# A hybrid decoder step on eight cores: token rows loaded first, early copies moved from VectorE to ScalarE, and the down projection ended as tokens by features

## The chip, the cores and the metric

The kernel runs on the 8 NeuronCores of one Trainium2 chip at once. Each core has TensorE (PE in the profile; PEld is its weight load), VectorE (DVE), ScalarE (ACT), GpSimd (POOL) and SyncE (SP, which here only issues transfers). The time is device microseconds of the slowest core, the median of several runs; lower is better.

## What is computed

One inference step of a decoder layer on 256 new prompt tokens (with 16 meta tokens ahead of them) and on 8 running sequences of 8 tokens. All is in 32-bit floats. The model width D is 2048, the feed-forward width 8192.

```python
def trunk_layer(x, lw, mlstm_fn, conv_fn):
    z = rmsnorm(x, g_mix) @ w_in + b_in            # q, k, v, gates i and f, o, u, c, b, ga, gb
    h = mlstm_fn(q, k * M_DK ** -0.5, v, zi, log_sigmoid(zf))   # matrix memory, 4 heads of 256
    h_a = sigmoid(zo) * h
    y_b = zb * causal_conv(zc * zu, w_conv)
    merged = sigmoid(zga) * (h_a @ p_a) + sigmoid(zgb) * (y_b @ p_b)
    x = x + merged @ w_o
    u = relu(rmsnorm(x, g_ffn) @ w_up)
    x = x + (u * u) @ w_down
    return x                                       # then y = rmsnorm(x, g_final)
```

## The kernel before

Each core takes 42 tokens of its own (32 prompt tokens, 2 before them for the convolution, 8 of one sequence) through the whole layer. So every core reads all the weights, 260 MB, once from device memory: the weights stream past the tokens. The stream is cut into **steps** of 128 x 1024 weights (512 KB); there are 498. Steps belong to **strips** of 1024 output columns: q, u, eight short k strips mixed with c and b, then o, ga0, ga1, gb0, gb1, pb0, v, pb1, pa0, pa1, wo0, wo1, up0 to up7, and the down strips dn0 (64 steps), dn1 (32, two row blocks packed side by side, 512 columns), dn2 and dn3 (16 each, four packed, 256 columns).

Two steps make a **chunk** of 1 MB. SyncE loads chunks into a ring of 8 (`raw`); chunk n waits until TensorE has used up chunk n - 8. So transfers run ahead of TensorE by at most 16 steps, and SyncE's queue runs dry when TensorE falls further behind than the ring allows.

A matmul at full rate takes a rounded operand, so each step is split in two. ScalarE writes the rounded half (`w_high`, L573), VectorE subtracts it from the weights (`w_low`, L827), and TensorE multiplies both with the tokens, which are split in the same way: high and low tokens stand in 84 columns of the stationary operand, and the result of a strip is 84 rows by 1024 columns in two PSUM banks. At a strip's end ScalarE copies the first bank to `strip_rows` (L583 to 590) and VectorE the second (L841 to 846); then TensorE adds the high and the low rows and turns them to features by tokens with eight small products against a constant (the fold, L1292). Biases, gates and merging follow in that layout.

The mLSTM needs all 336 tokens (prompt and the eight sequences), not only the core's own. They are loaded as rows (`x_tok`, 2.75 MB) behind the fifth, sixth and seventh chunk. ScalarE sums their squares and scales them, TensorE turns them in 12 pieces of up to 128 x 512 (L1337), VectorE multiplies each piece by a weight while it moves it to `x_all_T` (L892), and from that come two gate rows (16 products, one per step at fixed places), running sums and maxima of the gates on VectorE (`rows`, `row_maxima`, `row_exponents`, L903 to 920), scores, probabilities, and 17 products with the tokens (`y_block`) that the v strip needs.

The order on each engine is written out by hand: every engine has a function `beside(t)` which says what stands beside step t, by tables such as `X_AT` (turning of tokens), `GATES_AT`, `AT`, `SCORES_AT`, `PROBS` and `Y0`. Splits run 4 steps ahead of TensorE (`WR`). An engine does its instructions in that order; one that waits holds up the splits behind it.

At the end each down strip is folded to features by tokens. dn0 to dn2 are added to `x_T` by VectorE (L1072), squared by ScalarE (L730), summed over blocks by VectorE (L1095) and over partitions by TensorE (`r3_sums`). dn3 is added in TensorE. From the sum come the mean, the root and three refining steps on 128 x 42 values, and VectorE scales the output in two halves of 128 x 336 (L1220), each followed by its store of 128 rows of 1344 bytes.

Of the kernel before, what the change touches and what calls it, by code (L numbers as in the profile page):

```python
# [24 lines left out]
P = 128  # L25
# [52 lines left out]
DN = [(0, SB), (SB, SB // 2), (SB + SB // 2, SB // 4), (SB + 3 * SB // 4, SB // 4)]  # L78
# [65 lines left out]
UNSPLIT = {g + LEAD: ("kv", c) for c, g in enumerate(KV_AT)}  # L144
STATE_CHUNK = START[ID["v"]] // CHUNK
CHUNKS = []
for _g in range(0, NSTEP, CHUNK):
    if _g in UNSPLIT:
        CHUNKS.append(UNSPLIT[_g])
    CHUNKS.append(("w", _g // CHUNK))  # L150
CHUNK_OF = {c: n for n, c in enumerate(CHUNKS)}
LAST = 3
# [17 lines left out]
def build(nc, w_stream, c_own, kv_w, x_own, x_all, vecs, gate_w, gate_b, m0, kv_b, c_state, consts, rconsts,  # L170
          y_out, cp_out, cs_out, m_out, z_out):
    with ExitStack() as ctx:
# [25 lines left out]
        sum3 = tile("x2_sq_sums", [P, len(DN) - 1, NT])  # L198
# [44 lines left out]
        with ExitStack() as gen:  # L243
# [13 lines left out]
            x2_sq = tile("x2_sq", [P, KD, NT], stack=gen)  # L257
# [25 lines left out]
        junk = xaT[:].rearrange("p k t -> p (k t)")[:, 0:D]  # L283


        landed = [sem(f"chunk_landed{s}") for s in range(RING)]
        last_landed = [sem(f"second_step_landed{c}") for c in range(LAST)]
# [16 lines left out]
                                                               "rows_ready", "row_exps_ready"))  # L304
        s_q, s_qh, s_ql, s_qv = (sem(n) for n in ("q_T_ready", "q_high", "q_low", "q_products"))
# [17 lines left out]
        s_x2, s_sq3, s_sum3, s_x2g = sem("x2"), sem("x2_sq"), sem("x2_sq_sums"), sem("x2_g")  # L323
        s_r3p, s_ms3, s_rt3, s_yo = (sem(n) for n in ("r3_product", "r3_mean_sq", "r3_root", "y_ready"))
# [1322 lines left out]
```

## Time and profile before

| what | value |
| --- | --- |
| median of 3 runs | 828.12 us (826.25 to 828.15) |
| the profiled execution, time | 829.91 us |
| its span on the slowest core (core 6) | 828.1 us |
| spans of the eight cores | 817.4 to 828.1 us |
| busy shares on core 6 | PE 86%, VectorE 80%, ScalarE 68%, GpSimd 11% |
| moved by DMA on core 6 | 271.31 MB, 328 GB/s on average |
| the chain that ended last, by engine | PE 40%, DMA 36%, VectorE 9%, ScalarE 6% |

The times of instructions below are of this one execution, whose own time lies 1.8 us above the median of the runs and as much above its span. Matmuls are pipelined and the ends that the profile gives them are modelled, so a busy TensorE need not be one at its limit. In the slices, each digit is the busy share of a fortieth of the span (20.7 us) in tenths.

### The profile page before, as it was taken

What the parts mean: (1) busy time and instruction counts of PE and PEld (TensorE: products, weight loads), DVE (VectorE), ACT (ScalarE), POOL (GpSimd) and SP (SyncE); (2) the same over time, 40 slices, a digit from 0 to 9 for tenths busy, and PEclk for the clock granted to TensorE, in tenths of its full rate; (3) what the DMA queues carried; (4) which work ended last, traced back from release to release, by engine and by line L of the source; (5) the groups of instructions that cost most, each with busy time, mean ns of one, the idle gap of its engine ahead of it and who ended that gap; (6) DMA issues with size and microseconds to landing.
All of it is one profiled execution on the core that took longest, in us unless ns stands there. A gap on an engine that the chain in (4) does not pass through costs nothing.

```text
span 828.1 us, 12144 instructions; the slowest of 8 cores (817.4 to 828.1 us)
## 1 busy us (share of the span) xinstructions
PE 712.3 (86%) x3178; PEld 436.8 (53%) x3178; DVE 660.6 (80%) x683; ACT 564.9 (68%) x630; POOL 89.4 (11%) x85
## 2 busy tenths in 40 slices
PE   3688999998998999798889989889977787787786
PEld 1344766654665788464455545545534333353575
DVE  2669798888778999999787777778877777887876
ACT  4578686776776778477666666668756666676664
POOL 1001004000000131300000101117121000000000
PEclk9979699997898999799999999999999999999998
DMA  8999999999899899999999999999999999999993
GB/s 271 316 350 346 337 336 327 342 346 344 276 303 344 281 335 343 345 339 332 343 344 339 331 341 347 337 330 343 342 316 334 336 347 341 339 337 340 343 331 134
DMA packets 39181, 271.31 MB, mean 328 GB/s; under 512 B 4481, under 2 KB 5025, under 8 KB 6998
## 3 DMA queue, kind: packets, MB, share of 16 engines
q1 hardware_dynamic: 38168, 267.70, 95.6%
q0 software_dynamic: 480, 2.35, 0.8%
q10 hardware_dynamic: 472, 0.51, 0.3%
q8 instruction: 32, 0.52, 0.3%
q14 instruction: 29, 0.24, 0.1%
HBM read 268.98 MB, written 1.55 MB: 327 GB/s over the span
## 4 chain that ended last, share of the span: by engine, by line
PE 40%; DMA 36%; DVE 9%; ACT 6%; issue 6%; POOL 2%; SPq 1%; DVEq 0%; ACTq 0%; POOLq 0%
PE ps L1226 39%; DMA raw<-in_w_stream 34%; DVE w_low L827 7%; ACT w_high L573 5%; POOL v_by_sequence L517 2%; DMA raw<-in_kv_w 2%; PE ps L1337 1%; SPq L372 0%; ACT x_all_T L607 0%; SPq L382 0%; POOL merged L494 0%; DVE x_T L1072 0%; DVE z_c L1045 0%; ACT L676 0%; PE ps L1415 0%
## 5 line engine op out<-in xcount | busy, mean ns | idle before, releaser
L827 DVE TENSOR_TENSOR w_low<-raw,w_high 128x1024 fp32r<-128x1024 f32 x499 | 603.7, 1248 | 145.2 <-ACT w_high L573 140.1
L573 ACT ACTIVATE w_high<-raw 128x1024 fp32r<-128x1024 f32 x497 | 501.7, 1050 | 206.0 <-DMA raw<-in_w_stream 111.6
L1226 PE MATMUL ps<-w_high,x_own_high_low 128*84 128x512 f32 x544 | 194.7, 441 | 20.6 <-ACT w_high L573 19.3
L1226 PE MATMUL ps<-w_low,x_own_high_low 128*84 128x512 f32 x544 | 185.1, 423 | 22.2 <-DVE w_low L827 20.9
L1226 PEld LDWEIGHTS ps<-w_low,x_own_high_low 128*84 128x84 f32 x544 | 80.9, 162 | 95.7 <-issue 69.9
L1226 PEld LDWEIGHTS ps<-w_high,x_own_high_low 128*84 128x84 f32 x544 | 80.4, 162 | 74.2 <-issue 51.5
L1226 PE MATMUL ps<-w_low,u_high_low 128*84 128x512 f32 (+1 forms) x320 | 87.1, 369 | 31.9 <-DVE w_low L827 31.4
L1226 PE MATMUL ps<-w_high,u_high_low 128*84 128x512 f32 (+1 forms) x320 | 85.4, 364 | 5.5 <-ACT w_high L573 5.2
L1226 PEld LDWEIGHTS ps<-w_low,u_high_low 128*84 128x84 f32 x320 | 41.6, 153 | 72.7 <-issue 70.7
L1226 PEld LDWEIGHTS ps<-consts,strip_rows 84*128 84x128 f32 (+1 forms) x544 | 70.1, 202 | 4.8 <-issue 1.0
L1226 PE MATMUL ps<-consts,strip_rows 84*128 84x42 f32 (+1 forms) x544 | 68.1, 288 | 0.2 <-ACT strip_rows L590 0.2
L1226 PEld LDWEIGHTS ps<-w_high,u_high_low 128*84 128x84 f32 x320 | 44.6, 153 | 29.6 <-issue 19.0
L1226 PE MATMUL ps<-raw,x_all_T 128*128 128x384 f32 (+1 forms) x96 | 35.5, 508 | 0.4 <-DMA raw<-in_kv_w 0.4
L523 POOL TENSOR_TENSOR u_sq<-u_relu 128x336 f32<-128x336 f32 x8 | 12.4, 1549 | 159.5 <-ACT u_relu L718 159.5
L1226 PE MATMUL ps<-w_low,merged_high_low 128*84 128x512 f32 x64 | 21.0, 409 | 6.4 <-DVE w_low L827 6.2
L1226 PEld LDWEIGHTS ps<-raw,x_all_T 128*128 128x128 f32 (+1 forms) x96 | 18.0, 189 | 13.3 <-issue 5.9
L466 POOL TENSOR_TENSOR y_T_high_low<-y_g,y_T_high_low 128x480 fp32r<-128x480 f32 (+1 forms) x6 | 13.0, 2164 | 109.4 <-ACT y_T_high_low L668 109.4
L1226 PE MATMUL ps<-w_high,merged_high_low 128*84 128x512 f32 x64 | 20.2, 397 | 0.4 <-ACT w_high L573 0.3
L537 POOL TENSOR_TENSOR x_g<-x_T,vecs 128x336 f32<-128x336 f32 (+2 forms) x3 | 1.5, 514 | 169.8 <-DVE x_T L1072 169.8
L517 POOL TENSOR_SCALAR v_by_sequence<-v_tok,consts 80x129 f32<-80x129 f32 x8 | 18.6, 2344 | 6.2 <-ACT v_tok L643 6.2
L1226 PEld LDWEIGHTS ps<-w_low,merged_high_low 128*84 128x84 f32 x64 | 7.7, 151 | 18.5 <-issue 17.4
L1226 PE MATMUL ps<-w_low,h_a_high_low 128*84 128x512 f32 x32 | 11.5, 445 | 3.7 <-DVE w_low L827 3.7
(263 smaller groups left out, 442.0 us busy)
## 6 DMA issues: line engine op xcount, KB each, us to landing
raw<-in_w_stream SPq DMA_DIRECT2D x245, 1024.0 KB, 16.7
raw<-in_kv_w SPq DMA_DIRECT2D x8, 384.0 KB, 13.3
raw<-in_w_stream SPq DMA_DIRECT2D x6, 512.0 KB, 18.8
x_tok<-in_x_all SPq DMA_DIRECT2D x2, 1024.0 KB, 25.2
C_state<-in_c_state POOLq DMA_DIRECT2D x1, 1032.0 KB, 12.7
c_sample_out<-C_state POOLq DMA_DIRECT2D x1, 1032.0 KB, 13.1
raw<-in_c_own SPq DMA_DIRECT2D x1, 1024.0 KB, 9.0
x_tok<-in_x_all SPq DMA_DIRECT2D x1, 640.0 KB, 33.4
```

The lines of the kernel that those rows point to most:

```text
L466: g.tensor_tensor(yT_hl[:, 3 * b:3 * b + nb, :, NQ:Q2], yg[:, b % 2, 0:nb], yT_hl[:, 3 * b:3 * b + nb, :, 0:NQ].bitcast(F32), ALU.subtract ...
L517: g.tensor_scalar(vblk[:, i], vtok[0:nk, 2], con[0:nk, K_GRP + i:K_GRP + i + 1], None, ALU.mult).then_inc(s_vb, 1)
L523: g.tensor_tensor(u2[:, s % 2], ur[:, s % 2], ur[:, s % 2], ALU.mult).then_inc(s_u2, 1)
L537: g.tensor_tensor(xg[:, k], xT[:, k], per_block(vec[:, V_FIN + k0:V_FIN + k0 + nk], nk, NT), ALU.mult) \
L573: a.activation(wh[:, g % WR], raw[:, n % RING, g % CHUNK], ACT.Copy).then_inc(high_done, 1)
L827: v.tensor_tensor(wl[:, n % RING, g % CHUNK, c], raw[:, n % RING, g % CHUNK, c], wh[:, g % WR, c].bitcast(F32), ALU.subtract).then_inc(low ...
L1226: return nc.tensor.matmul(out, lhsT, rhs, start=start, stop=stop, skip_group_check=True)
L1337: ins = pe.transpose(M[b % 2][:, P * k:P * k + nk], xtok[0:nk, n, P * (4 * q + k):P * (4 * q + k + 1)], ident[0:nk, 0:nk])
```

## The change

Four things change together.

- **Loads.** The token rows are loaded right behind the first chunk. `X_AT`, `GATES_AT` and all that follows from them move to earlier steps: the 12 pieces are turned beside steps 11 to 33 (before 20 to 52), the gate products stand beside 38 to 75 (before 58 to 96), the scores beside 101 to 123 (before 117 to 137), the products with the tokens beside 136 to 168 (before 147 to 179). Steps between the parts of the softmax grow.
- **VectorE's copies.** For the 17 strips ahead of pb0 (`WHOLE`) ScalarE copies both PSUM banks with one instruction of 84 x 1024, and VectorE none. ScalarE also moves the 12 turned pieces to `x_all_T`, in four instructions each, as its scale is one value per partition, and adds the biases of the gate rows.
- **Gate rows.** Of their arithmetic VectorE keeps three places, some steps apart; GpSimd takes the subtractions and the row of maxima that is stored.
- **The end.** The down strips aren't folded. TensorE turns the residual `x_T` to tokens by features in PSUM and adds the high and low rows of the strip on top with one product (`x2`). ScalarE squares and sums along the row in one instruction, VectorE multiplies by `g_final`, which TensorE and ScalarE spread over 42 rows beside the early steps of dn0. Mean, root and refining are on 42 x 1 values. VectorE scales columns 0 to 1279 of the output and ScalarE the rest; they are stored as 42 tokens times 5 and 3 pieces of 1 KB.

The eight products `v_by_sequence` on GpSimd take another form of instruction, and the bookkeeping of chunks is rewritten; the order of chunks, their sizes and the last six steps' single landings stay.

```diff
-DN = [(0, SB), (SB, SB // 2), (SB + SB // 2, SB // 4), (SB + 3 * SB // 4, SB // 4)]
+X2 = [("dn0", 0, HALF, 0, "M0"), ("dn0", HALF, HALF, HALF, "M1"), ("dn1", 0, HALF, SW, "F0"),
+      ("dn2", 0, HALF // 2, SW + HALF, "F1"), ("dn3", 0, HALF // 2, SW + HALF + HALF // 2, "F0")]
+YW = 256
+Y_PARTS = [("dve", 0, 5 * YW), ("act", 5 * YW, D)]
-X_SQ, SQE = 8, 3
+X_SQ, SQE = 1, 2
-X_AT = [START[ID["k00"]] + (2 * b - 12 if b < 6 else 4 * (b - 6)) for b in range(len(XB))]
-GATES_AT = [START[ID["b"]] + (3 * k if k < 8 else 8 + 2 * k) for k in range(KD)]
+X_AT = [11 + 2 * b for b in range(len(XB))]
+GATES_AT = [38 + 5 * k // 2 for k in range(KD)]
-ROWS = GATES_END + 6
-AT = ROWS + 9
-SCORES_AT = [AT + 6 + 4 * k // 3 for k in range(KD)]
-PROBS = SCORES_AT[-1] + 2
-Y0, YE = PROBS + 8, 2
+AT = GATES_END + 18
+SCORES_AT = [AT + 8 + 3 * k // 2 for k in range(KD)]
+PROBS = SCORES_AT[-1] + 3
+Y0 = PROBS + 10
+Y_AT = [Y0 + 2 * k for k in range(KD + 1)]
+WHOLE = range(ID["pb0"])
...
             for n in range(len(CHUNKS)):
                 load(n)
-                if n in X_ALL_AFTER:
-                    k = X_ALL_AFTER.index(n)
-                    k0, nk = KEYS[k]
-                    sp.dma_start(xtok[0:nk, k], x_all[k0:k0 + nk, :]).then_inc(s_xall[k], 16)
+                if n == 0:
+                    for k, (k0, nk) in enumerate(KEYS):
+                        sp.dma_start(xtok[0:nk, k], x_all[k0:k0 + nk, :]).then_inc(s_xall[k], 16)
...
+            pool.wait_ge(s_brow, 1)
+            g.tensor_tensor(arow[:], ig, brow[:], ALU.subtract).then_inc(s_arow, 1)
+            pool.wait_ge(s_mx, 1)
+            g.tensor_tensor(dec5[:], m0e[:], mx5[:], ALU.subtract).then_inc(s_row, 1)
+            g.tensor_tensor(e1[:, 0:TP], arow[:, 0:TP], mx5[:, 0:1].to_broadcast([HR, TP]), ALU.subtract).then_inc(s_row, 1)
+            g.tensor_tensor(samples(e1), samples(arow), mx5[:, 1:].unsqueeze(2).to_broadcast([HR, NB, DS]),
+                            ALU.subtract).then_inc(s_row, 1)
...
                 n = min(P * BLOCKS[i], HALF)
                 out, src = z84[0:m, i % 2, 0:n], SLOT[PLACE[i]][0:m, 0, 0:n]
+                if i in WHOLE:
+                    out, src = z84[0:m, i % 2], SLOT[PLACE[i]][0:m].rearrange("p b n -> p (b n)")
...
+            def x_all_T(b):
+                n, q = XB[b]
+                k0, nk = KEYS[n]
+                act.wait_ge(s_xtr, b + 1)
...
+                for k in range(4):
+                    ins = a.activation(xaT[:, 4 * q + k, k0:k0 + nk], M[b % 2][:, P * k:P * k + nk], ACT.Copy,
+                                       scale=vec[:, V_MIX + 4 * q + k:V_MIX + 4 * q + k + 1])
+                ins.then_inc(s_xaT, 1)
...
+            def square(r):
+                name, c0, n, at, bank = X2[r]
+                act.wait_ge(s_x2, r + 1)
+                if r > 0:
+                    act.wait_ge(s_sq3, r)
+                a.activation(junk2[:, 0:n], x2_at[bank][0:NT, 0:n], ACT.Square, accum_out=ss2[:, r:r + 1]).then_inc(s_sq3, 1)
...
-                if NAMES[i] in PACKED:
+                if NAMES[i] in PACKED or i in WHOLE:
                     return
...
-                v.tensor_tensor(xaT[:, 4 * q:4 * q + 4, k0:k0 + nk], src,
-                                per_block(vec[:, V_MIX + 4 * q:V_MIX + 4 * q + 4], 4, nk), ALU.mult).then_inc(s_xaT, 1)
...
+            def x2_g(r):
+                name, c0, n, at, bank = X2[r]
+                if r == 0:
+                    dve.wait_ge(s_gbc, len(GB_AT))
+                dve.wait_ge(s_sq3, r + 1)
+                v.tensor_tensor(x2g[:, at:at + n], x2_at[bank][0:NT, 0:n], g_bc[:, at:at + n], ALU.mult).then_inc(s_x2g, 1)
...
+            def x2(r):
...
+                for b in range(n // P):
+                    product(out[:, P * b:P * (b + 1)], xT[:, at // P + b], ident, b == 0, False)
+                wait_evacuated(pe, i, c0 // HALF)
+                ins = product(out, con[0:M2, K_S84:K_S84 + NT], z84[0:M2, i % 2, c0:c0 + n], False, True)
+                ins.then_inc(s_x2, 1)
```

How the instructions stand now is shown at three places. The first is ScalarE beside steps 12 to 15, around the end of the strip q. Before (L573 is the rounding of a step, L607 sums squares of token rows, L585 copies the strip's first bank):

```order
L607 ACTIVATE x_all_T,sum_sq<-x_tok 128x2048
L573 ACTIVATE w_high<-raw 128x1024 x3
L607 ACTIVATE x_all_T,sum_sq<-x_tok 80x2048
L573 ACTIVATE w_high<-raw 128x1024
L585 ACTIVATE strip_rows<-ps,r_cols 84x512
```

And now (L616 rounds, L662 moves a turned piece, L629 copies the strip, L675 scales the next token rows):

```order
L616 ACTIVATE w_high<-raw 128x1024 x5
L662 ACTIVATE x_all_T<-ps,vecs 128x128 x4
L616 ACTIVATE w_high<-raw 128x1024
L629 ACTIVATE strip_rows<-ps,r_cols 84x1024
L675 ACTIVATE x_tok<-x_tok,r_cols 128x2048
```

The squares have moved ahead, the strip's copy is twice as wide, and the first turned piece is moved here, on ScalarE.

The second is VectorE at the gate rows, which stand beside steps 102 to 104 before. Before (y_g holds the forget gates, L827 is the low half of a step):

```order
L827 TENSOR_TENSOR w_low<-raw,w_high 128x1024 x3
L906 SCALAR_TENSOR_TENSOR y_g<-y_g,e_row 5x336
L907 SCALAR_TENSOR_TENSOR b_row<-gate_b,y_g 5x336
L908 TENSOR_TENSOR a_row<-y_g,b_row 5x336
L827 TENSOR_TENSOR w_low<-raw,w_high 128x1024
L911 TENSOR_REDUCE max_row<-a_row 5x1
L912 TENSOR_REDUCE max_row<-a_row 5x8
L913 TENSOR_TENSOR max_row<-max_row,m_row 5x9
```

And now, beside steps 82 to 85 (L986 adds the bias of the strip b):

```order
L975 SCALAR_TENSOR_TENSOR b_row<-gate_b,y_g 5x336
L911 TENSOR_TENSOR w_low<-raw,w_high 128x1024
L986 TENSOR_TENSOR z_b<-ps,vecs 128x336
L911 TENSOR_TENSOR w_low<-raw,w_high 128x1024 x2
L979 TENSOR_REDUCE max_row<-a_row 5x1
L980 TENSOR_REDUCE max_row<-a_row 5x8
L981 TENSOR_TENSOR max_row<-max_row,m_row 5x9
```

Three steps now lie between the running sum and the maxima, and the five operations behind the maxima are gone from VectorE. Ahead of the maxima VectorE waits for `a_row` from GpSimd.

The third is the end of TensorE's program. Before, behind the last products with the weights:

```order
L1226 MATMUL ps<-w_high,u_high_low 84x256 x2
L1226 MATMUL ps<-w_low,u_high_low 84x256 x2
L1226 MATMUL ps<-x_T,consts 128x42 x2
L1226 MATMUL ps<-consts,strip_rows 128x42 x2
L1226 MATMUL ps<-x_sq,ones 128x42 x2
```

And now:

```order
L1276 MATMUL ps<-w_high,u_high_low 84x256 x2
L1276 MATMUL ps<-w_low,u_high_low 84x256 x2
L1276 MATMUL ps<-consts,x_T 42x128 x2
L1276 MATMUL ps<-strip_rows,consts 42x256
L188 UNCONDITIONAL_BRANCH
```

The fold is one product instead of two, and the sum over partitions is gone.

## Rows read from the trace of the kernel before

**Rows 1.** The page, first line and part 2 (40 slices of the span).

```profile
span 828.1 us, 12144 instructions; the slowest of 8 cores (817.4 to 828.1 us)
DVE  2669798888778999999787777778877777887876
ACT  4578686776776778477666666668756666676664
GB/s 271 316 350 346 337 336 327 342 346 344 276 303 344 281 335 343 345 339 332 343 344 339 331 341 347 337 330 343 342 316 334 336 347 341 339 337 340 343 331 134
```

**Rows 2.** Spans and mean granted TensorE clock by core.

```profile
core 2: 820.7 us, clock 0.960
```

**Rows 3.** Busy us by engine, 190:290 us, cores 0, 1, 2, 6 in turn.

```profile
core 0: us, PE busy (x) PEld busy (x) DVE busy (x) ACT busy (x) POOL busy (x), PEclk, DMA share, GB/s
190.00:290.00 100.00, 92.90 (x432) 60.79 (x432) 84.77 (x126) 69.56 (x80) 7.58 (x4) 0.90 0.98 324
...
190.00:290.00 100.00, 92.99 (x466) 63.17 (x467) 88.78 (x129) 74.60 (x87) 11.68 (x5) 0.97 1.00 346
...
190.00:290.00 100.00, 93.25 (x470) 63.34 (x471) 90.17 (x130) 74.95 (x87) 10.89 (x5) 0.97 0.99 340
...
190.00:290.00 100.00, 92.03 (x416) 58.41 (x415) 83.08 (x124) 70.89 (x82) 3.62 (x3) 0.90 0.92 309
```

**Rows 4.** VectorE groups by form, core 6: count, busy us, mean ns, idle.

```profile
L827 DVE TENSOR_TENSOR w_low<-raw,w_high 128x1024 fp32r<-128x1024 f32 x497 | 602.5, 1250 | 145.2 <-ACT w_high L573 140.1 <-DVE x_T L1072 1.3 <-DVE merged L1056 0.5
L846 DVE COPY strip_rows<-ps 84x512 f32<-84x512 f32 x15 | 10.2, 680 | 0.0
L841 DVE TENSOR_SCALAR strip_rows<-ps,r_cols 84x512 f32<-84x512 f32 x9 | 6.6, 739 | 0.0
L892 DVE TENSOR_TENSOR x_all_T<-ps,vecs 128x512 f32<-128x512 f32 x8 | 5.4, 678 | 0.7 <-PE ps L1337 0.7
L892 DVE TENSOR_TENSOR x_all_T<-ps,vecs 128x320 f32<-128x320 f32 x4 | 1.9, 482 | 0.0
```

**Rows 5.** ScalarE groups by form, core 6, whole span.

```profile
L573 ACT ACTIVATE w_high<-raw 128x1024 fp32r<-128x1024 f32 x497 | 501.7, 1050 | 206.0 <-DMA raw<-in_w_stream 111.6 <-PE ps L1226 91.8 <-ACT u_relu L718 1.3
L585 ACT ACTIVATE strip_rows<-ps,r_cols 84x512 f32<-84x512 f32 x9 | 6.1, 681 | 4.9 <-PE ps L1226 4.9
L654 ACT ACTIVATE r_T_s<-ps 128x64 f32<-128x64 f32 x8 | 1.8, 219 | 0.0
```

**Rows 6.** Timeline, core 6: start us, us, instruction [idle before it <-releaser].

```profile
194.98 0.85 DVE L907 TENSOR_TENSOR_SCAN b_row<-gate_b,y_g 5x336 f32<-5x336 f32 x1
195.11 0.62 PE L1226 MATMUL ps<-w_high,x_own_high_low 128*84 128x512 f32 x2
198.38 0.92 PE L1226 MATMUL ps<-w_low,x_own_high_low 128*84 128x512 f32 x2 [2.64 <-DVE w_low L827]
199.10 1.05 PE L1226 MATMUL ps<-w_high,x_own_high_low 128*84 128x512 f32 x2
```

**Rows 7.** Timeline, core 6, beside a long GpSimd operation.

```profile
335.75 9.38 DVE L827 TENSOR_TENSOR w_low<-raw,w_high 128x1024 fp32r<-128x1024 f32 x4 [0.27 <-ACT w_high L573]
338.31 5.73 POOL L487 TENSOR_TENSOR C_state<-C_state,decay_bc 128x1032 f32<-128x1032 f32 x2
```

**Rows 8.** Timeline, core 6: a VectorE scaling from SBUF to SBUF.

```profile
262.86 0.36 DVE L998 TENSOR_SCALAR probs<-probs,cols 128x272 f32<-128x272 f32 x1
```

**Rows 9.** Timeline, core 6, the last 18 us.

```profile
810.39 0.39 PE L1226 MATMUL ps<-x_sq_sums,ones 128*128 128x42 f32 x2 [0.76 <-DVE x_sq_sums L1095]
819.48 0.41 PE L1226 MATMUL ps<-w_low,u_high_low 128*84 128x256 f32 x2
820.05 0.38 ACT L590 ACTIVATE strip_rows<-ps 84x256 f32<-84x256 f32 x1 [2.24 <-PE ps L1226]
824.81 0.93 DVE L1220 TENSOR_TENSOR x_g<-x_g,r_bc 128x336 f32<-128x336 f32 x2 [0.17 <-DVE r_bc L867]
825.39 0.82 SPq L386 DMA_DIRECT2D y_out<-x_g  x2
```

More of the change, by code:

```diff
@@ L143, with chunks @@
 LEAD = 2
[L144 to L152, printed above, removed]
+OWN_AT = START[ID["v"]]
+def chunks():
+    out, g, kv = [], 0, 0
+    while g < NSTEP:
+        while kv < NKV and KV_AT[kv] + LEAD < g + CHUNK:
+            out.append(("kv", kv, 0))
+            kv += 1
+        end = OWN_AT if g < OWN_AT else OWN_AT + DB if g == OWN_AT else NSTEP
+        n = min(CHUNK, end - g)
+        out.append(("own" if g == OWN_AT else "w", g, n))
+        g += n
+    return out
+CHUNKS = chunks()
+CHUNK_OF = {g: (n, g - g0) for n, (kind, g0, size) in enumerate(CHUNKS) if kind != "kv" for g in range(g0, g0 + size)}
+KV_CHUNK = [n for n, c in enumerate(CHUNKS) if c[0] == "kv"]
+SINGLE = [g for g in range(NSTEP - 6, NSTEP) if CHUNK_OF[g][1] > 0]
 RING = 8
@@ L342, in with_r1, with wait_evacuated, strip_free @@
             return name in ("q", "u", "c", "b", "o") or name[0:2] in ("ga", "gb")
+        def wait_evacuated(engine, i, bank):
+            if bank == 0 or i in WHOLE:
+                engine.wait_ge(evac_a, i + 1)
+            else:
+                engine.wait_ge(evac_d, i + 1 - len(WHOLE))
+        def strip_free(engine, i):
+            if i >= 2 and NAMES[i - 2][0:2] != "dn":
+                engine.wait_ge(folded, i - 1)
+            elif i >= 2:
+                engine.wait_ge(s_x2, max(r for r in range(len(X2)) if X2[r][0] == NAMES[i - 2]) + 1)
         def rows_of(name):
             return Q2 if name == "v" else M2
-        X_ALL_AFTER = [4, 5, 6]
-        Y_PARTS = [(0, KD // 2), (KD // 2, KD)]
+        GB_AT = [START[ID["dn0"]] + 8 + 4 * q for q in range(D // HALF)]
         CR = [("p", d, 0, 1) for d in range(DB)]
@@ L793, in beside @@
                     root2()
+                for q in range(len(GB_AT)):
+                    if t == GB_AT[q] + 2:
+                        g_final_rows(q)
             x_own_high(0)
@@ L1472, in _ @@
                 for i in range(NS - 1):
-                    if g == END[i] + 3:
+                    if g == END[i] + 3 and NAMES[i][0:2] != "dn":
                         fold(i)
+                for r in range(len(X2) - 1):
+                    if g == END[ID[X2[r][0]]] + 3:
+                        x2(r)
                 if g == OWN_R:
@@ L1502, in _ @@
                     r2_sums()
-                for s in range(len(DN) - 1):
-                    if g == END[ID[f"dn{s}"]] + 8:
-                        r3_sums(s)
-            fold(NS - 1)
-            r3_sums(len(DN) - 1)
+                for q in range(len(GB_AT)):
+                    if g == GB_AT[q]:
+                        g_final_product(q)
+            x2(len(X2) - 1)
 _PROGRAM = {}
@@ L1564 @@
                "w_o": np.asarray(w_o)[0], "w_up": np.asarray(w_up)[0], "w_down": np.asarray(w_down)[0]}
-    w_stream = np.empty((NSTEP // CHUNK - 1, P, CHUNK, SW), np.float32)
-    own = START[ID["v"]], START[ID["v"]] + DB
-    for g, (i, k) in enumerate(STEPS[0:own[0]] + STEPS[own[1]:]):
+    w_stream = np.empty(((NSTEP - DB) * P, SW), np.float32)
+    for g, (i, k) in enumerate(STEPS):
+        n, j = CHUNK_OF[g]
+        kind, g0, size = CHUNKS[n]
+        if kind == "own":
+            continue
+        row = g0 - (DB if g0 > OWN_AT else 0)
+        block = w_stream[row * P:(row + size) * P].reshape(P, size, SW)[:, j]
         name, w, r0, c0, _ = STRIPS[i]
```

339 lines of the change are left out of this document (167 added, 172 removed).

## The prediction, made before the changed kernel ran

> **What bounds the kernel now.** I read the page's slices first, then the spans by core, then the busy times of the stretch in which the cores differ, and last the instructions in it.
>
> The slices of transferred data [rows 1] stand at 330 to 346 GB/s almost everywhere. So the stream of weights is the bound, and an engine's time counts only where TensorE falls further behind than the ring of 16 steps, because SyncE's queue then runs dry. The slices show such a place: 276, 303 and 281 GB/s in slices 11, 12 and 14, about 207 to 290 us. VectorE is the crowded engine ahead of it: 9, 7, 9, 8, 8, 8 and 8 tenths busy in slices 4 to 10, 62 to 207 us, where ScalarE has 8, 6, 7, 7, 6, 7 and 6.
>
> The spans say what this costs. Core 6 sets the time with 828.1 us; core 2 needs 820.7 [rows 2]. Between 190 and 290 us core 2 moves 340 GB/s, core 6 only 309, with a DMA share of 0.92 [rows 3]. That is 31 GB/s x 100 us = 3.1 MB, or 3.1 MB / 340 GB/s = 9.1 us of stream. The spans differ by 7.4 us, so core 6 wins some 2 us back later. Core 0 has the same weakness (324 GB/s), and its neighbour core 1 is faster than all (346). The two together move 670, nearly the 680 of two undisturbed cores, so I don't take core 1's 817.4 us as a floor for all: it gained what core 0 left. Core 2 is the floor that I use.
>
> Why core 6 starves stands in the timeline [rows 6]. At 195 us VectorE is in the gate rows (the running sum, L907), TensorE then waits 2.64 us for a `w_low`, and the next pair of matmuls takes 1.05 us where one at 195.11 us took 0.62. The granted clock of the stretch agrees: 0.90 on cores 0 and 6, 0.97 on cores 1 and 2 [rows 3]; the slow pairs run at the lower of the two levels (1.2 against 2.4 GHz). So a short wait for VectorE is followed by slow matmuls, and these push TensorE beyond the ring. A core that escapes the slow spell doesn't starve.
>
> **The change part by part.**
>
> *VectorE's copies.* Ahead of pb0 VectorE loses 17 copies of a second bank and 12 turned pieces. By the rows of the same form [rows 4]: 9 x 0.739 + 8 x 0.680 = 12.1 us and 5.4 + 1.9 = 7.3 us. With the row operations that go to GpSimd that is about 20 us. Its own step needs 1.25 us [rows 4], and the stream delivers one in 0.524 MB / 0.340 = 1.54 us, so in the first 300 us (some 195 steps) VectorE has about 57 us for everything else; the change returns a third of it. The gate rows no longer stand in one block either: three steps lie between the running sum and the maxima.
>
> *ScalarE's new work.* Each copy becomes 84 x 1024 instead of 84 x 512. The short form takes 0.681 us [rows 5]; doubling gives at most 0.68 more, and the slope of L573 (1.05 us for 1024 columns) some 0.4. I take 0.5: 17 x 0.5 = 8.5 us. The 12 pieces become 48 instructions of 128 x 128 or less. Between the 128 x 64 form, 0.219 us, and the 512 form, 0.681 us [rows 5], a straight line gives 0.285 at 128: 13.7 us. The bounds are 48 x 0.219 = 10.5 and 48 x 0.681 = 32.7. Together 22 us, 19 to 41. ScalarE is 4 to 8 tenths busy in its first five slices [rows 1], 104 us with 30 tenths of 20.7 us busy, so about 40 us are free there (a slice digit is rounded down, so less than that). Of the new work some 16 us (the pieces and the copies of q and the first short strips) fall there, and the rest is spread. So I cost it at nothing. The cover is ScalarE's slack; without it each us is a us by which TensorE lags, and only beyond 16 steps does it reach the stream.
>
> *The order of loads.* The bytes are the same. The 2.75 MB of token rows now stand ahead of the second chunk, so that arrives 2.75 / 0.340 = 8.1 us later, and TensorE waits there with nothing to do, where before it waited behind chunks 5 to 7. The stream doesn't stop, and the ring is empty at that point, so TensorE need only keep the stream's pace afterwards: 0 us. The gate products now end at step 75 instead of 96, when the strips k are still running.
>
> *GpSimd's rows.* Six operations of 5 x 336 or less move to GpSimd. VectorE waits for `a_row`, with the splits of later steps queued behind, and TensorE waits for those. The waiting is covered by three steps, 4.6 us of stream. One row speaks against moving work there: beside a long GpSimd operation four `w_low` took 9.38 us, 2.35 each instead of 1.25 [rows 7]. If this holds for small rows too, each us on GpSimd costs VectorE up to a us; from the running sum's 0.85 us [rows 6] as nearest row, taken once to three times for the three of them that have most of a row, that is 2.6 to 7.7 us of VectorE in about eight steps. I take the low end, because they are plain subtractions; eight steps have 8 x 0.29 = 2.3 us of room for it, so it is covered but for 0.3 us. The Trainium skill, "SBUF — State Buffer", section "SBUF: two separate sides", says that a VectorE operation with two SBUF inputs and a GpSimd operation that reads SBUF exclude each other for a whole instruction; the 2.35 us agree, and by that rule the rows moved to GpSimd are no free work. That outcome is the first rival.
>
> *The starving itself.* VectorE's relief of 20 us ahead of 190 us, and the gate rows' three places, take away the wait of 2.64 us. Then core 6 has what core 2 has: 828.1 - 820.7 = -7.4 us. What is late next is the stream.
>
> *The end.* TensorE's wait for the block sums and its product (0.76 + 0.39 us [rows 9]) go; VectorE gets `x2_g` and the squares' small operations in those steps instead: -0.5, between -1.2 and 0. Behind the last weights product (819.48 + 0.41 = 819.89 us [rows 9]) 8.2 us of span are left before. There one product of TensorE falls out, 0.4 to 0.8 us. VectorE's last scaling grows: two of 336 columns took 0.93 together, so the first store could start after 0.46 us [rows 9]; now 1280 columns stand ahead of it. A scaling from SBUF to SBUF took 0.36 us for 272 columns [rows 8], so 1280 take 0.36 x 1280 / 272 = 1.7 us, or by the slope of `w_low` (1.25 us for 1024) 1.56. ScalarE's 768 columns run beside it. The refining on 42 x 1 instead of 128 x 42 saves little per instruction, 0.1 to 0.3 in all. The stores go out from 42 partitions instead of 128, in pieces of 1 KB instead of 1.3 KB; no row before shows that form, and the nearest is the store of [rows 9] of the same bytes, so nothing, with 1 us either way. Sum: -0.6 + 1.15 - 0.2 = +0.3, bounds -1.0 to +1.5. The Trainium skill, "VectorE: DVE Perf Modes", section "Mode 2×_2P — use both read ports for one tensor", lets a scaling of this kind with one tensor run at two results per cycle; by that the 1280 columns take about 0.8 us and the sum is -0.5, but the row of 272 columns shows no such speed, so I stay with it.
>
> Total: -7.4 - 0.5 + 0.3 = -7.6 us on the profiled execution, a span of 820.5. Its own time is 829.91, so 822.3; against the median, 1.8 us lower, 820.5. Eight cores rarely all meet the best case, and the slowest counts, so I add half a us: **821.0 us**.
>
> **The rivals.**
>
> *A: a wait comes back at the new gate rows.* VectorE waits for GpSimd's `a_row`, or both slow each other as in [rows 7], and TensorE again waits more than 2 us, with slow pairs after it. For it: the 2.6 to 7.7 us above; against it: three steps between, and a less crowded VectorE. If about one core in eight loses half of the 9.1 us, the time is 821 + 4.6 = 826.
>
> *B, slower: ScalarE becomes the bound early.* It does its work in order, so 48 small instructions, squares and scalings of token rows stand ahead of the splits of steps 11 to 42. At 0.681 us each the pieces take 32.7 us, and the pairs after the wait for the second chunk may run at 1.05 us. 16 steps of ring hold 24.6 us; the extra work must exceed ScalarE's slack (1.54 - 1.05 = 0.49 us per step x 30 = 15 us) by that before the stream stops. It decides from about 40 us of extra work, and then each us counts on all cores. The pieces' 32.7 us and slow pairs in some 21 steps (two pairs each, 2 x 0.43 x 21 = 18 us) make 51, 11 above that point: 832. Against it: the row of 0.219 us.
>
> *C: the floor lies lower.* If undisturbed cores all run like core 1 (its 346 GB/s was no loan), or the end is shorter by a few us, the time falls to 821 - 5 = 816. For it: the span of 817.4; against it: the sum of 670 for the pair.
>
> *D: nothing of it is felt*, since other stretches starve core 6 again (316 GB/s in slice 30) or the slow matmuls come back at other places: the same time as A, counted with it.
>
> **How the numbers follow.** Forecast 0.62 (821.0, its own spread 818.5 to 824), A and D 0.15 (826), B 0.08 (832), C 0.15 (816). The range takes in C and most of A's near side: 815 to 827.5. About 0.3% (2.5 us) is what a measurement of this kernel can tell from no change, so faster means below 825.6 and slower above 830.6: faster 0.62 + 0.15 = 0.77, the same 0.15, slower 0.08.
>
> **What would show it.** Right: 190 to 290 us at about 340 GB/s on every core and a DMA share near 1.00; eight spans within some 3 us of each other, near 820; no wait of TensorE above 1 us for `w_low` at the gate rows, and no slow pairs there; L662 near 0.29 us; the wide copy near 1.1 to 1.2; VectorE's 1280 columns at 1.5 to 1.7 us and about 8.5 us from the last weights product to the end. Wrong: one core above 824 with a stretch below 320 GB/s (A, and the timeline there names the wait), a stream that stops before 100 us with ScalarE busy throughout (B), or all spans below 818 (C).

## The result: 0.8% slower, and the profile after

The changed kernel takes 834.74 us (median of 4 runs, 832.66 to 849.64), the kernel before 827.2 on the same chip: ratio 1.0077, 95% interval 1.0051 to 1.0103. The forecast was 821.0, faster. One of the four, 849.64, had a disturbed die and is left out of the ratio; the median of the other three is 833.65.

The profiled execution took 832.66 us. Page of the changed kernel, first line and three lines of part 2 (core 0, against core 6 in [rows 1]):

```profile
span 831.1 us, 12185 instructions; the slowest of 8 cores (825.7 to 831.1 us)
...
DVE  2566678798787998899887778769967777787775
ACT  3798877877767786577675666657747766676664
...
GB/s 241 341 347 337 283 330 325 331 331 341 315 335 317 337 345 340 345 332 339 343 345 320 344 344 343 331 341 343 342 301 327 343 344 344 330 338 342 346 331 102
```

VectorE is relieved as planned: 6, 6 and 7 tenths in slices 4 to 6, where it had 9, 7 and 9. ScalarE went up to 7, 9, 8 and 8 in slices 2 to 5 (5, 7, 8 and 6 before). The transfer rate is lower in slices 5 to 10, and higher in 11, 12 and 14, where core 6 starved before. The spans are close together, as the forecast wanted, but at 826 to 831 us, not at 820: their mean rose from 822.2 to 827.8 us. By stretch (busy us by engine, granted clock, DMA share, GB/s; cores 2 and 6, which stand for all):

```profile
core 2: us, PE busy (x) PEld busy (x) DVE busy (x) ACT busy (x) POOL busy (x), PEclk, DMA share, GB/s
100.00:190.00 90.00, 87.15 (x429) 53.83 (x428) 72.46 (x63) 71.05 (x89) 23.55 (x21) 0.98 0.99 327
190.00:290.00 100.00, 93.08 (x477) 64.61 (x475) 87.68 (x120) 75.07 (x85) 4.79 (x4) 0.98 0.99 329
...
100.00:190.00 90.00, 86.62 (x433) 53.06 (x431) 71.53 (x63) 70.90 (x88) 23.56 (x21) 1.00 0.99 331
190.00:290.00 100.00, 92.36 (x467) 63.30 (x468) 87.45 (x119) 75.11 (x84) 4.72 (x3) 0.98 0.98 328
```

In the second stretch the cores had 309 (core 6) to 346 GB/s (core 1) before [rows 3], and 329 in the mean of the eight; now all have 328 to 331, and 330 in the mean. The rate was lost in the first stretch: 337 to 341 before, 327 to 332 now. Core 2 before:

```profile
100.00:190.00 90.00, 87.45 (x437) 54.35 (x435) 78.98 (x79) 70.53 (x86) 16.46 (x13) 1.00 1.00 340
```

The clock shows that the gate rows were cured: 0.97 to 0.98 in the second stretch, where cores 0 and 6 had 0.90. Something else holds all cores back by the same amount from 100 us on (cores 0, 6 and 7, at 321 to 329 GB/s, from 50 us).

The transfers show what. DMA issues of core 2 in 100 to 190 us: transfer, count, KB each, median us from issue to landing, first the kernel before, then the changed one:

```profile
raw<-in_w_stream SPq DMA_DIRECT2D x30, 1024.0 KB, 15.9
```

```profile
raw<-in_w_stream SPq DMA_DIRECT2D x29, 1024.0 KB, 8.3
```

A chunk takes 1.05 MB / 340 GB/s = 3.1 us of stream. Before, it was issued five chunks ahead of its landing; now less than three. SyncE's queue is nearly empty, as TensorE gives ring slots back late. My reading, which the experiments test, is that TensorE is late since ScalarE is. ScalarE of core 2, changed kernel, beside steps 14 to 17 (start us, us, instruction):

```profile
50.69 1.13 ACT L662 ACTIVATE x_all_T<-ps,vecs 128x128 f32<-128x128 f32 x4
51.69 1.07 ACT L616 ACTIVATE w_high<-raw 128x1024 fp32r<-128x1024 f32 x1
52.64 1.11 ACT L629 ACTIVATE strip_rows<-ps,r_cols 84x1024 f32<-84x1024 f32 x1
53.64 2.01 ACT L675 ACTIVATE x_tok<-x_tok,r_cols 128x2048 f32<-128x2048 f32 x1
55.53 1.06 ACT L616 ACTIVATE w_high<-raw 128x1024 fp32r<-128x1024 f32 x1
56.47 1.13 ACT L662 ACTIVATE x_all_T<-ps,vecs 128x128 f32<-128x128 f32 x4
57.48 2.02 ACT L616 ACTIVATE w_high<-raw 128x1024 fp32r<-128x1024 f32 x2
```

There is no idle time in it. Two splits (2.0 us) and one piece (1.0 us) fill 3.0 of the 3.08 us that the stream takes for two steps; the strip's copy and the scaling of token rows (1.0 and 2.0 us) have no room at all.

### The profile page after: what moved, and what is told of

Its sections match the earlier page's. It is cut to its first block, busy times and chain, and to the rows that moved or that the text cites. A ratio compares the mean times of both kernels' runs of the same rounds, so it can differ in the third digit from the quotient of the medians.

```text
span 831.1 us, 12185 instructions; the slowest of 8 cores (825.7 to 831.1 us)
## 1 busy us (share of the span) xinstructions
PE 708.3 (85%) x3206; PEld 435.4 (52%) x3206; DVE 643.5 (77%) x645; ACT 584.1 (70%) x689; POOL 86.6 (10%) x88
## 4 chain that ended last, share of the span: by engine, by line
DMA 39%; PE 34%; DVE 9%; ACT 9%; issue 6%; POOL 2%; SPq 0%; ACTq 0%; DVEq 0%; POOLq 0%
DMA raw<-in_w_stream 39%; PE ps L1276 34%; DVE w_low L911 7%; ACT w_high L616 7%; ACT x_all_T L662 1%; ACT x_all_T L651 0%; ACT strip_rows L629 0%; PE ps L1408 0%; DVE x_all_T L1135 0%; SPq L417 0%; POOL merged L541 0%; POOL a_row L489 0%; POOL e_row L492 0%; POOL z_b L502 0%; DVE z_c L1105 0%
## 5 line engine op out<-in xcount | busy, mean ns | idle before, releaser
L616 ACT ACTIVATE w_high<-raw 128x1024 fp32r<-128x1024 f32 x497 | 502.7, 1053 | 191.8 <-DMA raw<-in_w_stream 119.6
L1276 PE MATMUL ps<-w_high,x_own_high_low 128*84 128x512 f32 x544 | 192.1, 436 | 22.9 <-ACT w_high L616 22.8
L1276 PE MATMUL ps<-w_low,x_own_high_low 128*84 128x512 f32 x544 | 181.7, 416 | 22.1 <-DVE w_low L911 21.6
L1276 PEld LDWEIGHTS ps<-consts,strip_rows 84*128 84x128 f32 (+1 forms) x512 | 65.7, 201 | 3.9 <-issue 0.2
L1276 PE MATMUL ps<-consts,strip_rows 84*128 84x42 f32 (+1 forms) x512 | 63.7, 287 | 0.0
L571 POOL TENSOR_TENSOR u_sq<-u_relu 128x336 f32<-128x336 f32 x8 | 12.6, 1574 | 172.6 <-ACT u_relu L782 172.6
L513 POOL TENSOR_TENSOR y_T_high_low<-y_g,y_T_high_low 128x480 fp32r<-128x480 f32 (+1 forms) x6 | 11.3, 1884 | 106.4 <-ACT y_T_high_low L732 106.4
L634 ACT ACTIVATE strip_rows<-ps 84x1024 f32<-84x1024 f32 (+3 forms) x19 | 14.2, 748 | 7.4 <-PE ps L1276 7.4
L1276 PE MATMUL ps<-x_g,x_tok 128*128 128x128 f32 (+1 forms) x96 | 15.1, 295 | 2.4 <-DVE w_inter_bc L1070 2.4
L1408 PE MATMUL ps<-consts,x_tok 128*128 128x128 f32 (+1 forms) x48 | 8.0, 296 | 10.1 <-ACT x_all_T L662 7.3
```

The source lines that it names most:

```text
L513: g.tensor_tensor(yT_hl[:, 3 * b:3 * b + nb, :, NQ:Q2], yg[:, b % 2, 0:nb], yT_hl[:, 3 * b:3 * b + nb, :, 0:NQ].bitcast(F32), ALU.subtract ...
L571: g.tensor_tensor(u2[:, s % 2], ur[:, s % 2], ur[:, s % 2], ALU.mult).then_inc(s_u2, 1)
L616: a.activation(wh[:, g % WR], raw[:, n % RING, j], ACT.Copy).then_inc(high_done, 1)
L634: ins = a.activation(out, src, ACT.Copy)
L1276: return nc.tensor.matmul(out, lhsT, rhs, start=start, stop=stop, skip_group_check=True)
L1408: ins = pe.transpose(M[b % 2][:, P * k:P * k + nk], xtok[0:nk, n, P * (4 * q + k):P * (4 * q + k + 1)], ident[0:nk, 0:nk])
```

## The experiments

They ran in three series, on chips (1, 2 and 13 on record) whose transfers are slower: about 335 GB/s, and the kernel before takes 839 to 840 us in each. So they are compared by their ratio to the kernel before in the same series, and the changed kernel was run again. Expected times in us are those of the first chip (before 827, changed 835). As a measure of how late TensorE is I use the end of step 54 (last product with `w_low` of that step, median of the eight cores in the one profiled execution of each run). It scatters: `e6_store`, which is the changed kernel in all but its stores, has 123.4 us where the changed kernel itself has 121.8. Theory S: ScalarE is too full in steps 11 to 42. Theory L: the early loads and the early side products themselves are to blame.

**The pieces back on VectorE** (`e1_pieces`).

```diff
 # ScalarE, beside(t)
-                for b in range(len(XB)):
-                    if t == X_AT[b] + 3:
-                        x_all_T(b)
...
 # VectorE, beside(t)
+                for b in range(len(XB)):
+                    if t == X_AT[b] + 1:
+                        x_all_T(b)
```

> Only the 12 turned pieces go back to VectorE (12 instructions there instead of 48 on ScalarE); loads, times, whole copies, gate rows and the end stay as changed. Theory S (ScalarE is too full in steps 11 to 42, so TensorE falls more than a ring behind and, being busy all the time until 290 us, can't catch up): ScalarE loses 13 us of work, the last product of step 54 comes at about 111 us instead of 119.6, the stretch 100 to 290 us moves 338 to 340 GB/s instead of 329, and the median falls by 6 to 8 us, to about 827. Theory L (the early loads and the earlier side products are to blame: ScalarE stands idle for the second chunk and TensorE has more to do early): step 54 stays at 118 to 120 us and the median at 833 to 835.

Measured: ratio 0.9998 (0.9980 to 1.0016), step 54 at 113.5 us. Core 2 by stretch, and its transfers in 100 to 190 us:

```profile
core 2: us, PE busy (x) PEld busy (x) DVE busy (x) ACT busy (x) POOL busy (x), PEclk, DMA share, GB/s
100.00:190.00 90.00, 86.00 (x418) 53.99 (x417) 73.28 (x74) 69.66 (x86) 23.54 (x21) 0.96 1.00 333
190.00:290.00 100.00, 95.15 (x482) 66.39 (x482) 85.64 (x109) 74.66 (x84) 9.09 (x4) 0.97 1.00 335
```

```profile
raw<-in_w_stream SPq DMA_DIRECT2D x28, 1024.0 KB, 16.3
```

The stream is full (DMA share 1.00) and the queue deep again. The whole loss is gone with 48 instructions of ScalarE; early loads, early products, gate rows on GpSimd and the new end are all still there. L falls as a cause by itself.

**The strips' copies cut in two again** (`e2_copies`).

```diff
-WHOLE = range(ID["pb0"])
+WHOLE = range(0)
```

> Only the copies of the 17 strips are cut in two again (ScalarE first bank, VectorE second). Theory S: ScalarE loses 17 x 0.45 = 7.6 us, some 4 of it before step 54, so step 54 comes some 3 to 4 us earlier and the median falls by 2 to 4 us, to about 831. Theory L: no change, 833 to 835.

Measured: ratio 1.0029 (1.0009 to 1.0050), step 54 at 120.3 us. The ratio lies between those of the kernel before and of the changed kernel (1.0052 below, 1.0067 in `e6_store`), as S expects, but its interval overlaps both intervals of the latter; the lag shrinks by 1.5 us only (121.8 below), less than S expects and no more than the measure scatters.

**Loads and places of the token work as before** (`e4_times`).

```diff
-X_SQ, SQE = 1, 2
+X_SQ, SQE = 8, 3
-X_AT = [11 + 2 * b for b in range(len(XB))]
+X_AT = [START[ID["k00"]] + (2 * b - 12 if b < 6 else 4 * (b - 6)) for b in range(len(XB))]
...
-                if n == 0:
-                    for k, (k0, nk) in enumerate(KEYS):
+                if n in (4, 5, 6):
+                    k0, nk = KEYS[n - 4]
...
```

The places of the gate products, scores and products with the tokens, and of GpSimd's rows, change with them.

> Only the order of loads and the places of the token work go back (token rows behind chunks 5 to 7, pieces at steps 20 to 52, gate products to step 96); pieces and whole copies stay on ScalarE, the gate rows stay split over VectorE and GpSimd, whose block of rows moves behind its y products so that it can't hold them up. Theory S: ScalarE has the same work, only the last six pieces lie 4 steps apart instead of 2, so about half of the loss comes back: step 54 at 114 to 116 us and a median of 829 to 831. Theory L: step 54 at 111 us, a median of 826 to 828.

Measured: ratio 1.0019 (0.9996 to 1.0043), step 54 at 114.5 us. The lag is where S put it, the ratio between L's (0.999 to 1.001) and S's (1.002 to 1.005), nearer to S's. So the same ScalarE work does little harm where it is spread to step 52; whether any, the interval, which holds 1, leaves open. That isn't because ScalarE idles less: it waits 10.7 us for chunks there (three waits, core 2), where the changed kernel waits 6.3.

**The changed kernel again, on a slower chip** (`e7_after_again`).

> The changed kernel itself, unaltered, beside the two below on one chip. All theories: a ratio to the kernel before of 1.006 to 1.009 as in the first measurement (1.0077), step 54 ending at about 120 us, 327 to 331 GB/s in 100 to 290 us.

Measured: ratio 1.0052 (1.0017 to 1.0087), step 54 at 121.8 us, core 2 at 326 and 325 GB/s in the two stretches, 8.8 us from issue to landing. The loss is there on this chip too; that it is smaller isn't clear of the intervals.

**Half of the pieces back** (`e8_half`).

```diff
 # ScalarE
-                for b in range(len(XB)):
+                for b in range(1, len(XB), 2):
...
 # VectorE
+                for b in range(0, len(XB), 2):
+                    if t == X_AT[b] + 1:
+                        x_all_T(b)
...
```

> Of the 12 turned pieces the even ones go back to VectorE, the odd ones stay on ScalarE (24 instructions, about 6.6 us of ScalarE instead of 13). If the time is lost in proportion to ScalarE's extra work: ratio 1.003 to 1.005 and step 54 at 116 us. If there is a point below which the ring of 16 steps hides it: ratio 0.999 to 1.002, the stretch 100 to 290 us at the rate of the rest.

Measured: ratio 0.9995 (0.9962 to 1.0027), step 54 at 116.7 us. The lag is halved as in the first case, though not evenly: cores 2, 4 and 6 end step 54 at 120 to 123 us, the others at 115 to 117. The time is as in the second case. The interval of the ratio just reaches half of the loss (1.0026); the mean of the eight spans, 834.6 us over the runs, does not (before 834.4, changed 838.6, half of the way 836.5). So there is a point below which the ring hides the lag. Core 2 here has 8.4 us from issue to landing, as little as the changed kernel: a short time alone is no loss yet.

**Idle work on ScalarE, once and twice** (`e9_idle_work`, `e11_idle_double`). Pieces on VectorE, and in their old places ScalarE copies into a spare tile:

```diff
+            def idle_copies():
+                for k in range(4):
...
+                    a.activation(spare[:, k % 2], ident, ACT.Copy, scale=vec[:, V_MIX + k:V_MIX + k + 1])
...
-                        x_all_T(b)
+                        idle_copies()
```

> As the run with the pieces on VectorE, but ScalarE does 48 idle copies of 128 x 128, four at each place where the pieces stood, into a spare tile that nobody reads. Theory S (ScalarE's time is what is short, whatever the work is for): the loss is back, ratio 1.005 to 1.008, step 54 within 3 us of the changed kernel's. Rival W (TensorE is held up because it waits for ScalarE to empty the two PSUM banks of the turned pieces): nothing comes back, ratio 0.998 to 1.001, step 54 as with the pieces on VectorE.

> The run with idle copies on ScalarE, doubled: pieces on VectorE, and 96 idle copies of 128 x 128 on ScalarE at the places of the pieces, some 28 us of its time. Theory S with a knee (the ring hides a lag until about 119 us at step 54, then every us costs a us): step 54 at 126 to 128 us, below 325 GB/s in 100 to 190 us, ratio 1.007 to 1.013. If ScalarE's time isn't what was short: ratio below 1.003.

Measured, 48 copies: step 54 at 119.8 us, 6.3 later than without them and 2.0 short of the changed kernel; ratio 0.9991 (0.9954 to 1.0028). The lag is back and the time is not: on the time alone this run spoke for W. The mean span is half back (836.3 us, where 834.4 is before and 838.6 changed). 96 copies settled that ScalarE's time alone can do it: step 54 at 133.9 us, ratio 1.018 (1.0144 to 1.0216; three runs), more than S expected. Their cost by form, and core 2's first stretch:

```profile
L676 ACT ACTIVATE spare<-consts,vecs 128x128 f32<-128x128 f32 x96 | 29.2, 387 | 0.0
```

```profile
100.00:190.00 90.00, 87.70 (x419) 55.48 (x418) 67.65 (x59) 73.80 (x102) 13.13 (x12) 0.93 0.88 290
```

Work that nobody waits for, on ScalarE alone, starves the stream. What part W has at 48 pieces is not shown. In the changed kernel TensorE did wait for the emptying of pieces; with 48 idle copies it waited for `w_low` instead (core 2, 10 to 100 us, the waits of TensorE, the changed kernel first):

```profile
PE ps L1408 <- ACT x_all_T L662: 7.8, 6, 3.1
```

```profile
PE ps L1303 <- DVE w_low L925: 8.1, 18, 0.9
```

All waits of TensorE in that stretch come to 27.4 us in the changed kernel, 27.5 with 48 idle copies and 22.3 with the pieces on VectorE. So in sum the waits go with ScalarE's time; the 2 us of lag, and the time, that 48 idle copies don't give may be W.

**All early copies back on VectorE** (`e12_all_copies_back`): both edits, `e1_pieces` and `e2_copies`.

> The 12 pieces and the second banks of the 17 strips, all back on VectorE; early loads, gate rows over two engines and the new end stay. If relief of VectorE is what pays: 17 x 0.71 + 7.3 = 19 us come back to VectorE, the gate rows hold TensorE up again, ratio 1.003 to 1.006. If only ScalarE's time counts and VectorE has room early: as with the pieces alone on VectorE, ratio 0.998 to 1.001, mean span within 1 us of that run.

Measured: ratio 1.0006 (0.9981 to 1.0032), step 54 at 115.3 us; TensorE's longest wait for `w_low` in 100 to 300 us is 1.1 us, 2.6 before. So 19 us of relief for VectorE, the change's main aim, buy nothing that can be measured: early loads and gate rows in three places, partly on GpSimd, are enough for the gate rows.

**The kernel before, on a slower chip** (`e10_before_look`).

> The kernel before, unaltered, for one profile on this chip. If core 2's 820.7 us was what an undisturbed core needs, cores that don't starve at 190 to 290 us here are 6 us or more below the spans of the run with the pieces on VectorE, scaled to this chip. If a core that doesn't starve is only fast because others give up transfer rate, the mean of the eight spans before is no lower than the mean of that run.

Measured: spans 830.0 to 837.8 us, mean 833.8; the run with the pieces on VectorE has 831.2 to 836.9, mean 834.3. Cores 2 and 4 starve in 190 to 290 us, at 312 and 316 GB/s, and still the mean is no higher than in a run in which no core does. Over all timed runs compared, the mean of the eight spans and that of the slowest core are:

| run | ratio | step 54, us | mean span, us | slowest core, us |
| --- | --- | --- | --- | --- |
| before (in three series) | 1 | 112.2 | 834.1 to 834.4 | 837.3 to 838.8 |
| e1_pieces | 0.9998 | 113.5 | 834.6 | 837.4 |
| e13_pieces_two_queues (below) | 1.0009 | 113.8 | 835.2 | 838.5 |
| e4_times | 1.0019 | 114.5 | 835.2 | 838.6 |
| e12_all_copies_back | 1.0006 | 115.3 | 834.3 | 838.3 |
| e8_half | 0.9995 | 116.7 | 834.6 | 837.8 |
| e9_idle_work | 0.9991 | 119.8 | 836.3 | 838.8 |
| e2_copies | 1.0029 | 120.3 | 836.0 | 840.0 |
| e7_after_again | 1.0052 | 121.8 | 838.6 | 843.3 |
| e6_store (below) | 1.0067 | 123.4 | 838.3 | 842.7 |
| e11_idle_double | 1.018 | 133.9 | 850.4 | 853.1 |

Two things stand in this table. Up to 116.7 us at step 54 the mean span is flat at 834.1 to 835.2; from 121.8 to 133.9 us it rises by 11.8 us for 12.1 us of lag, about one for one (12.1 for 10.5 from `e6_store`). And no version without starving is below 834; a DMA share of 1.00 (`e1_pieces`) says that this is the stream, though no run here changed the stream itself.

**The stores at the end** (`e6_store`, `e13_pieces_two_queues`). First rows of 4 KB instead of 1 KB; then, with the pieces on VectorE, ScalarE's part stored from its own queue.

```diff
-YW = 256
-Y_PARTS = [("dve", 0, 5 * YW), ("act", 5 * YW, D)]
+YW = 1024
+Y_PARTS = [("dve", 0, YW), ("act", YW, D)]
```

> Only the stores at the end change: y in rows of 4 KB, 1024 columns scaled by VectorE and 1024 by ScalarE, instead of rows of 1 KB in 1280 and 768. If the size of a piece is what makes the last store take 3.6 to 3.7 us until the end (2.3 before), it takes 2.5 or less and the median falls by about 1 us. If the number of rows (42 partitions instead of 128) does it, it stays at 3.6 and so does the median, 834 to 835.

```diff
 # ScalarE, y(); SyncE leaves this part out
+                        act.wait_ge(s_yo[name], 1)
+                        act.dma_start(y_out[c0 // YW:c1 // YW].rearrange("b p n -> p b n"),
+                                      x2g[:, c0:c1].rearrange("p (b n) -> p b n", n=YW)).then_inc(s_outy, 16)
```

> The pieces on VectorE, and ScalarE's part of y (columns 1280 to 2047) stored from ScalarE's own queue, so that both stores start together, not 0.46 us apart. If a store from 42 rows takes its 3.6 us by itself: from the last weights product to the end 8.25 us instead of 8.7 to 8.8. If the two stores share what makes them slow: 8.7 as before. The time moves by 0.5 us at most, ratio 0.998 to 1.001; only the profile tells it.

Measured: with rows of 4 KB 3.54 to 3.65 us from the last store to the end, against 3.57 to 3.70 (ratio 1.0067, 1.0042 to 1.0091: the starving is all in it). So the size of a piece isn't it. With two queues the stores start 0.05 us apart, and the end comes 8.81 to 8.92 us after the last weights product, not earlier than the 8.68 to 8.86 with one: the two share what makes them slow, as the second expectation has it. Ratio 1.0009 (0.9991 to 1.0027). What is left is the 42 rows; no run here stored from 128 rows with the rest of the new end.

No version was shown to be faster than the kernel before.

## Why the prediction was wrong, by its steps

**"So I cost it at nothing" (ScalarE's new work) is the step that failed.** The sizes were right in sum, and by luck: 48 instructions took 13.3 us, estimated 13.7, but each takes 0.385 us, not 0.285, and they overlap in a row. By form (core 0):

```profile
L662 ACT ACTIVATE x_all_T<-ps,vecs 128x128 f32<-128x128 f32 x32 | 9.2, 385 | 0.0
...
L662 ACT ACTIVATE x_all_T<-ps,vecs 128x80 f32<-128x80 f32 x16 | 4.1, 388 | 0.0
...
L629 ACT ACTIVATE strip_rows<-ps,r_cols 84x1024 f32<-84x1024 f32 x9 | 10.1, 1119 | 2.6 <-PE ps L1276 2.6
```

Each takes this long whether it has 128 columns or 80, four in a row 1.13. The cover was wrong. The 40 us of free time in five slices were a sum over 104 us, and 23 of them lie in the first two slices (4 and 5 tenths busy [rows 1]), before 41 us; the first piece on ScalarE starts at 50.7. (In slices 4 to 10 that row reads 8, 6, 8, 6, 7, 7 and 6, fuller at slice 6 than I read it.) Core 2, changed kernel, ScalarE's waits in 10 to 100 us, and one line of core 0's timeline:

```profile
ACT L641 <- DVE x_g L936: 12.0, 1, 12.0
ACT w_high L616 <- DMA raw<-in_w_stream: 6.3, 2, 5.9
...
ACT w_high L616 <- PE ps L1276: 2.5, 3, 1.8
```

```profile
25.25 1.06 ACT L616 ACTIVATE w_high<-raw 128x1024 fp32r<-128x1024 f32 x1 [7.06 <-DMA raw<-in_w_stream]
```

12 us pass before the first weights can be split, and 6 to 7 while the token rows hold up the second chunk. Counted where the pieces stand, beside steps 14 to 36: 22 splits, 12 pieces, two scalings of 1.9 us, three copies and one small rounding kept ScalarE of core 2 busy for 40 us, and the stream gives 22 x 1.54 = 34. That is a lag of some 6 us by the count, 28 us of work without the pieces; `e1_pieces` took away 8.3 us at step 54.

**Rival B was the mechanism, its point of decision was far off.** B was given 0.08, and it was to start at 40 us of extra work: 24.6 us of ring and 15 of slack. It came with some 21 us (13.3 for the pieces, 17 x 0.45 for the copies). The ring isn't free cover: in the kernel before a chunk is issued 15.9 us ahead of its landing, so by 1.54 us per step ten steps of the sixteen are already in flight. The loss starts somewhere between 117 and 122 us at step 54, 3 to 8 us behind `e1_pieces`. And once late, TensorE stays late: it is 92 to 97% busy in the two stretches from 100 to 290 us, and 8.3 us of lag at step 54 (changed kernel against `e1_pieces`) are 8.2 us at step 168.

**"Then core 6 has what core 2 has: -7.4 us" failed too.** The wait of 2.64 us is gone, and with ScalarE relieved all cores run at 334 to 337 GB/s in 190 to 290 us (`e1_pieces`). But the time is that of before. The step took the span of a good core for one that all would reach. I set core 1 against its neighbour and core 2 against nothing, and read four cores of eight. On others the slow clock and the starving don't go together (the kernel before, cores 3 and 5):

```profile
190.00:290.00 100.00, 93.99 (x448) 62.43 (x449) 85.64 (x126) 71.13 (x82) 10.12 (x4) 0.91 1.00 336
```

```profile
190.00:290.00 100.00, 92.14 (x457) 60.99 (x456) 88.67 (x131) 74.98 (x87) 8.40 (x4) 0.97 0.98 328
```

The mean of the eight spans before, 822.2 us on the first chip, was the number to start from. What evening out could win was at most slowest less mean, 828.1 - 822.2 = 5.9 us in that one execution and 3 to 4 on average in the table. None of it came: the mean stays the same without starving, and cores differ by 3 to 4 us in the new versions too. Whether a core that starves leaves its rate to others or wins the time back later, no run here takes apart. Of the 12.6 us between 821.0 and 833.65 this step makes 7.4 and ScalarE 4.3 to 6.4 (an estimate: 0.52% and 0.77% of 827.2).

**The order of loads at 0 us** holds by itself (`e1_pieces`, `e12_all_copies_back`), not beside a full ScalarE (`e4_times`).

**Rival A didn't come.** TensorE's longest wait for `w_low` in 100 to 300 us fell from 2.6 to 1.1 us; in sum these waits are no shorter (us in total, times, longest; the slowest core of each, before first):

```profile
PE ps L1226 <- DVE w_low L827: 5.4, 6, 2.6
```

```profile
PE ps L1276 <- DVE w_low L911: 6.4, 9, 1.1
```

A price on VectorE was there: mean `w_low` on core 2 in 100 to 190 us rose (the kernel before, then the changed one):

```profile
L827 DVE TENSOR_TENSOR w_low<-raw,w_high 128x1024 fp32r<-128x1024 f32 x59 | 70.0, 1225 | 10.7 <-ACT w_high L573 10.2 <-DVE gate_o L926 0.3
```

```profile
L911 DVE TENSOR_TENSOR w_low<-raw,w_high 128x1024 fp32r<-128x1024 f32 x56 | 70.7, 1309 | 18.4 <-ACT w_high L616 18.0 <-DVE z_b L986 0.3
```

That is 56 x 0.084 = 4.7 us, inside the 2.6 to 7.7 that were given, and above the 2.3 that I took to be covered; VectorE's idle time of 18 us covered it. That GpSimd is its cause, no run here shows apart.

**The end behind the last weights product: +0.3 forecast, about +0.8 measured** (from 8.23 to 9.00 us on the slowest cores; +0.6 in the mean of the eight), within its bounds, but put together otherwise. Whether the 0.5 us ahead of it were won, no run shows apart. The timeline of the changed kernel, core 0:

```profile
821.69 0.42 PE L1276 MATMUL ps<-w_low,u_high_low 128*84 128x256 f32 x2
...
825.99 0.94 ACT L810 ACTIVATE x_all_T<-x_all_T,x_sum_sq 42x768 f32<-42x768 f32 x1 [1.38 <-DVE x_sum_sq L950]
826.00 0.88 DVE L1271 TENSOR_SCALAR x_all_T<-x_all_T,x_sum_sq 42x1280 f32<-42x1280 f32 x1
826.95 0.83 SPq L421 DMA_DIRECT2D y_out<-x_all_T  x2
```

The scaling took 0.88 us, not 1.7, and the last store is issued 5.30 us after the last product (5.93 before). The Trainium skill, "VectorE: DVE Perf Modes", section "Mode 2×_2P — use both read ports for one tensor", lets such a scaling run at two results per cycle, and the trace agrees: with the 0.745 us that 1024 columns took in `e6_store`, a column costs (0.877 - 0.745) / 256 = 0.5 ns, where `w_low` with its two tensors takes 1.25 us for 1024, and the rest, 0.2 us, is fixed. I scaled one row of 272 columns [rows 8] through zero; most of its 0.36 us is that fixed part. What cost time was the store, from the last issue to the end 3.6 to 3.7 us where it was 2.3 to 2.6.

## What to carry to other kernels

Before work is moved to a "free" engine, count its instructions between the two steps that frame the new work against what the stream gives there; a busy share over slices counts idle time before the first data, which nothing can use. A ring hides only what isn't already in flight: read the time from issue to landing, and compare it with the time one transfer needs. When all cores stream at once, start from the mean of the spans, not from the best core.

## What the runs showed of the hardware

The two stores of 344 KB in all keep the DMA busy for 2.6 us from 42 rows, and for 1.1 us from 128 rows. Core 0, DMA from the first store on, before (window 818.9 to 821.7 us) and changed (826.9 to 831.2 us):

```profile
DMA packets 288, 0.34 MB, mean 123 GB/s; under 512 B 32, under 2 KB 288, under 8 KB 288
```

```profile
DMA packets 364, 0.34 MB, mean 80 GB/s; under 512 B 28, under 2 KB 364, under 8 KB 364
```

The packets under 512 B, of 4 bytes each, come to 16 for each of the two stores before and 14 now. The Trainium skill, "DMA: Bandwidth & Descriptors", section "Why a DMA increments its semaphore by 16 and not by 1", says that each engine that takes part posts its end by itself, and that their number is the largest up to 16 that divides the slowest dimension of both sides, here the rows: 14 for 42. The trace agrees. By this the same work would take a seventh longer (16 / 14, an estimate). But the packets with data also took 23.9 us in all, where the same bytes took 14.7 before; why, no run here takes apart.
